# Hybrid block with PEER experts: packed weights, a reordered start and residual path, modulation products on VectorE

### Which function is being tuned?

```python
sh_a, sc_a, ga_a, sh_f, sc_f, ga_f = modulation(c, w_mod, b_mod)      # silu(c) @ w_mod + b_mod, 6 x 1024 columns
u  = modulate(rmsnorm(x, pre_mix_g), sh_a, sc_a)                      # and uc from ctx and c_ctx
rq, rk, rv, rg, dq, dk, dv, gr, gd = split_cols(u @ w_in)             # the context gives keys and values only
p_ret  = retention_out(bidir_retention(...), rg, ret_gn_g, w_br_ret)  # 4 heads
p_diff = diff_out(diff_attention_blocks(...), diff_gn_g, w_br_diff)   # 8 heads: softmax_a - lam * softmax_b
mix = (sigmoid(gr) * p_ret + sigmoid(gd) * p_diff) @ w_out
x = x + ga_a * rmsnorm(mix, post_mix_g)
f = modulate(rmsnorm(x, pre_ffn_g), sh_f, sc_f)
x = x + ga_f * rmsnorm(peer_ffn(f, ...), post_ffn_g)  # per token: 8 heads x top 16 of 128*128 experts, rows of u and v gathered
```

### Which lines change?

All weights are packed on the host into blocks in which each partition's data of one load is contiguous; one load replaces two or three of slices. At the start, the first modulation product goes ahead of the token transposes, the context tokens are loaded and treated last. In the diff stage, VectorE makes the modulation row: per part of 256 columns eight scaled additions (`ts`, then `stt`), four at the end of each attention step, and the small matmul sums the 128 partitions against `ones`; FILL loses its "m" entries and the projections their wait for the row. At the mix, ScalarE squares out of PSUM, VectorE scales by `row_ga` out of PSUM, both residual steps lose an operation, and matmuls of later mixes are cut so that the queries and scores of tiles 0 and 1 go in between. Top-k pieces of units 2 to 5 move.

```diff
-        (("t", 2), ("m", 0), ("p", 3), ("p", 4), ("t", 3)), (("t", 4), ("p", 5), ("m", 1)))
+        (("t", 2), ("p", 3), ("p", 4), ("t", 3)), (("t", 4), ("p", 5)))
...
+        def packed(w, *index):
+            lead = w
+            for i in index[:-1]:
+                lead = lead[i]
+            last = index[-1]
+            if isinstance(last, int):
+                return lead[last].rearrange("p (k n) -> p k n", k=KT)
+            return lead[bass.ds(last, 1)].rearrange("o p (k n) -> p (o k) n", k=KT)
...
         load(x_in[:, 0:NT, :], x_v, "ld_x")
+        for n in range(4):
+            load(WC[n], packed(w_mod1, n), f"w_mod1_{n}")
+            if n == 1:
+                load(dec, decays.partition_broadcast(P), "ld_dec")
+                load(lamb, lam.partition_broadcast(P), "ld_lam")
         load(x_in[:, NT:NTA, :], ctx_v, "ld_ctx")
-        for n in range(4):
-            load(WC[n], w_mod_v[:, :, n * C1:(n + 1) * C1], f"w_mod1_{n}")
         def ret_load(h, j):
-            for dst, base, width in (((0, RQ0, RDK), (RDK, RK0, RDK)), ((0, RV0, RDV),), ((0, RG0, RDV),))[j]:
-                load(slots[j][0][:, :, dst:dst + width], w_in_v[:, :, bass.ds(h * width + base, width)], f"ret_w_{j}")
+            load(slots[j][0], packed(w_ret, j, h), f"ret_w_{j}")
...
# TensorE, start
+        mod1(0)
+        for t in range(NT):
+            turn_x(t)
+        for n in range(1, 4):
+            if n >= 2:
+                pe.wait_ge(s("mod1_row"), n - 1)
+            mod1(n)
+            turn_mod1(n - 1)
+        turn_mod1(3)
+        for t in range(NT, NTA):
+            turn_x(t)
...
# TensorE, diff stage
-            if t in (0, 3):
-                pe.wait_ge(s("d_row"), 2 * h + 1 + (1 if t else 0))
...
-        def mod(h, u):
-            pe.wait_ge(s("mod_w"), 32 * h + 16 * u + 16)
-            pe.wait_ge(s("d_tfree"), 6 * h + 3 * u + 4)
-            vector_product(ps[:, 7 - u, :], slice(0, G1), lambda k: mod_w[:, k, :])\
-                .then_inc(s("mod_used"), 1)
         def turn_mod(h):
-            pe.wait_ge(s("d_row"), 2 * h + 3)
+            pe.wait_ge(s("d_row"), h + 1)
...
-                          mod_row[:, j * P:(j + 1) * P], of_group, start=True, stop=True)
+                                 mod_row[:, j * P:(j + 1) * P], ones[:, 0:2], start=True, stop=True)
+            last.then_inc(s("mod_turned"), 1)
...
# VectorE, diff stage (fill_d)
-                elif kind == "m":
-                    dve.wait_ge(s("mod_used"), 2 * h + u + 1)
-                    cp(mod_row[:, u * G1:(u + 1) * G1], ps[:, 7 - u, 0:G1]).then_inc(s("d_row"), 1)
+            u, first = step // 2, step % 2 * 4
+            row = mod_row[:, u * G1:(u + 1) * G1]
+            if step == 0:
+                dve.wait_ge(s("mod_turned"), h + 1)
+            if first:
+                dve.drain()
+            else:
+                dve.wait_ge(s("mod_w"), 32 * h + 16 * u + 16)
+            for k in range(first, first + 4):
+                if k == 0:
+                    last = ts(row, mod_w[:, 0, :], csil[:, 0, 0:1], None, ALU.mult)
+                else:
+                    if k > first:
+                        dve.drain()
+                    last = stt(row, mod_w[:, k, :], csil[:, k, 0:1], row, ALU.mult, ALU.add)
+            if first:
+                last.then_inc(s("mod_used"), 1)
+            if step == 3:
+                dve.drain()
+                dve.sem_inc(s("d_row"), 1)
...
# TensorE, mix
-        for i in range(3):
-            mix(i)
+        mix(0)
+        mix(1)
         keys_of(0, 6)
-        queries_of_tile(0)
-        for i in range(3, 6):
-            mix(i)
-        queries_of_tile(1)
-        mix(6)
+        mix(2, 0, 6)
+        turn_f(0)
+        mix(2, 6)
+        tile_queries(0)
+        mix(3, 0, 1)
+        tile_scores(0)
+        mix(3, 1)
+        mix(4)
+        mix(5)
+        turn_f(1)
+        mix(6, 0, 2)
+        tile_queries(1)
+        mix(6, 2, 3)
+        tile_scores(1)
...
# VectorE, residuals
+        def mix_scale(i):
+            t, n = MIX[i]
+            dve.wait_ge(s("mix_summed"), i + 1)
+            half = slice(n * 512, (n + 1) * 512)
+            tt(f_sb[:, t, half], ps[:, 4 + i % 2, :], row_ga[:, half], ALU.mult).then_inc(s("mix_scaled"), 1)
...
-            stt(f_sb[:, t, :], f_sb[:, t, :], rstd[:, t:t + 1], row_ga, ALU.mult, ALU.mult)
-            dve.drain()
-            tt(x1[:, t, :], x1[:, t, :], f_sb[:, t, :], ALU.add).then_inc(s("x1_ready"), 1)
+            stt(x1[:, t, :], f_sb[:, t, :], rstd[:, t:t + 1], x1[:, t, :], ALU.mult, ALU.add).then_inc(s("x1_ready"), 1)
+            dve.drain()
+            tt(f_sb[:, t, :], x1[:, t, :], row_af, ALU.mult)
...
-            stt(f_sb[:, t, :], x1[:, t, :], rstd[:, 4 + t:5 + t], row_af, ALU.mult, ALU.mult)
-            dve.drain()
-            tt(f_sb[:, t, :], f_sb[:, t, :], row_bf, ALU.add).then_inc(s("f_ready"), 1)
+            stt(f_sb[:, t, :], f_sb[:, t, :], rstd[:, 4 + t:5 + t], row_bf, ALU.mult, ALU.add).then_inc(s("f_ready"), 1)
```

More of the change, by code:

```diff
@@ L82 @@
 FILL = ((("p", 0), ("p", 1), ("t", 0)), (("p", 2), ("t", 1)),
-        (("t", 2), ("m", 0), ("p", 3), ("p", 4), ("t", 3)), (("t", 4), ("p", 5), ("m", 1)))
+        (("t", 2), ("p", 3), ("p", 4), ("t", 3)), (("t", 4), ("p", 5)))
+TOPKS = [(((), (), (), ())), (((), (), ((3, 0), (3, 1)), ((3, 2), (3, 3)))), (((), (), (), ((4, 0), (4, 1)))),
+         ((((4, 2), (4, 3)), ((5, 0), (5, 1)), ((5, 2),), ((5, 3),)))]
+TOPKS += [tuple(((n + 2, g),) for g in range(4)) for n in range(4, UNITS - 2)] + [((),) * 6] * 2
 def shape_constants():
@@ L105, in shape_constants, with pieces, build @@
     return small.astype(np.float32), dist.astype(np.float32), rope.astype(np.float32)
-def build(nc, x, ctx, c_pair, w_mod, rows, w_in, decays, lam, w_br_ret, w_br_diff, w_out,
+def pieces(w, starts, width):
+    return np.stack([w[:, :, c:c + width].reshape(P, -1) for c in starts])
+def build(nc, x, ctx, c_pair, w_mod1, w_mod2, rows, w_ret, w_diff, w_gate, decays, lam, w_branch, w_out,
           w_q, keys, peer_uv, small, dist, rope, out, debug=None):
@@ L376, in _ @@
                 sp.wait_ge(s("gate_split"), n - 1)
-            load(gate_raw[n % 2], w_in_v[:, :, n * G1 + GR0:(n + 1) * G1 + GR0], f"gate_w_{n % 2}")
+            load(gate_raw[n % 2], packed(w_gate, n), f"gate_w_{n % 2}")
         for n in range(8):
@@ L382, in _ @@
                 sp.wait_ge(s("br_split"), n - 1)
-            load(branch_raw[n % 2], br_v[n % 2][:, :, n // 2 * G1:(n // 2 + 1) * G1], f"br_w_{n % 2}")
+            load(branch_raw[n % 2], packed(w_branch, n), f"br_w_{n % 2}")
         load(x1, x_v, "ld_x2")
@@ L424, in slot_product, with turn_x @@
             return product3(out_ap, t, lambda k: slots[n][2][:, k, :], lambda k: slots[n][1][:, k, :], src)
-        pe.wait_ge(s("ld_small"), 16)
-        for t in range(NTA):
+        def turn_x(t):
             pe.wait_ge(s("xn_ready"), t + 1)
@@ L448, in turn_mod1 @@
             last.then_inc(s("mod1_turned"), 1)
[L450 to L454, removed]
+        pe.wait_ge(s("ld_small"), 16)
+        pe.wait_ge(s("ld_rows"), 16)
+        pe.transpose(ps[:, 4, 0:NROWS], rowsT[0:NROWS, :], small_t[0:NROWS, 0:NROWS]).then_inc(s("rows_turned"), 1)
+        pe.wait_ge(s("csil_ready"), 1)
+        mod1(0)
[6 more added lines that the diff above has]
+            turn_mod1(n - 1)
         turn_mod1(3)
+        for t in range(NT, NTA):
+            turn_x(t)
         with pe.Fori(0, RH // 2) as i:
@@ L463, in turn @@
                     pe.wait_ge(s("r_tfree"), 6 * h + t + 1)
+                    if t == 1 and b == 0:
+                        pe.wait_ge(s("xt_act"), NTA)
+                        pe.wait_ge(s("xt_dve"), NTA)
                     if t == 1:
@@ L686, in queries_of_tile, with tile_scores @@
             for a in range(2):
-                product(ps[:, 2 + a, 0:P], lambda k: wq_t[:, k, a * P:(a + 1) * P],
+                product(ps[:, (2 if t < 2 else 4) + a, 0:P], lambda k: wq_t[:, k, a * P:(a + 1) * P],
                         lambda k: fT[:, k, t * P:(t + 1) * P]).then_inc(s("q_proj"), 1)
-            if t in (1, 2):
+        def tile_scores(t):
+            if t >= 1:
                 pe.wait_ge(s("topk_done"), t)
@@ L695, in queries_of_tile, with mix @@
             last.then_inc(s("scored"), 1)
-        def mix(i):
+        def mix(i, first=0, end=KT):
             t, n = MIX[i]
-            if i >= 2:
-                pe.wait_ge(s("mix_out"), i - 1)
-            else:
+            if first == 0 and i >= 2:
+                pe.wait_ge(s("mix_scaled"), i - 1)
+            elif first == 0:
                 pe.wait_ge(s(f"out_w_{n}"), 16)
-            product(ps[:, 4 + i % 2, :], lambda k: mT[:, k, t * P:(t + 1) * P],
-                    lambda k: WC[n][:, k, :]).then_inc(s("mix"), 1)
+            for k in range(first, end):
+                last = pe.matmul(ps[:, 4 + i % 2, :], mT[:, k, t * P:(t + 1) * P], WC[n][:, k, :],
```

(186 more changed lines are left out.)

80 lines of the change are left out of this document (31 added, 49 removed).

### What does the profiler show before the change?

How to read it: one execution, slowest core, us unless ns; L and a number is a source line. 1 busy time by engine, 2 the same in 40 slices (tenths; PEclk the granted TensorE clock), 3 DMA queues, 4 the chain that set the end, 5 groups by cost and what they waited for, 6 DMA issues and landing times.

```text
span 2335.4 us, 24154 instructions
## 1 busy us (share of the span) xinstructions
PE 2001.0 (86%) x8169; PEld 1240.9 (53%) x8169; DVE 1363.0 (58%) x3068; ACT 598.3 (26%) x1421; POOL 809.5 (35%) x586
## 2 busy tenths in 40 slices
PE   4999989999977999899888797797898887888876
PEld 2788878777867999454333343343343333333332
DVE  4322224444447353377776776767767767777766
ACT  5111123333333231242221221222222221221223
POOL 0222232211122333134444444444444444444442
PEclk8999999999989999999999899999898998998998
DMA  8111123222221133389999999999999999999997
GB/s 297 51 41 54 35 75 107 63 81 65 79 73 55 36 109 109 111 355 375 421 418 420 421 408 421 422 395 422 419 392 421 413 407 422 408 407 422 421 421 297
DMA packets 168701, 628.76 MB, mean 269 GB/s; under 512 B 10176, under 2 KB 95008, under 8 KB 102944
## 3 DMA queue, kind: packets, MB, share of 16 engines
q0 software_dynamic: 73728, 536.90, 55.7%
q1 hardware_dynamic: 94880, 90.71, 12.2%
HBM read 625.48 MB, written 2.10 MB: 269 GB/s over the span
## 4 chain that ended last, share of the span: by engine, by line
PE 52%; DMA 29%; DVE 12%; ACT 2%; issue 2%; DVEq 2%; POOL 0%; SPq 0%; ACTq 0%
PE ps L747 14%; DMA region_ab<-in_peer_uv,wring 11%; PE ps L404 10%; DMA work<-in_peer_uv,wring 10%; PE ps L411 7%; PE ps L413 7%; PE ps L412 7%; DMA wring<-in_peer_uv,wring 5%; PE ps L548 2%; DMA region_u<-in_peer_uv,wring 2%; DVE stat L1246 1%; PE ps L575 1%; DVE region_ab L1451 1%; DVE work L1451 1%; PE ps L496 1%
## 5 line engine op out<-in xcount | busy, mean ns | idle before, releaser
L1528 POOL DMA_INDIRECT work<-in_peer_uv,wring x188 | 219.3, 1166 | 339.0 <-PE ps L747 261.9
L1528 POOL DMA_INDIRECT region_ab<-in_peer_uv,wring x186 | 214.4, 1153 | 259.2 <-PE ps L747 243.7
L1451 DVE CUSTOM_DVE_ANT_0 work<-work,region_z 128x1024 f32<-128x1024 f32 x188 | 228.2, 1224 | 125.1 <-DMA work<-in_peer_uv,wring 118.3
L1451 DVE CUSTOM_DVE_ANT_0 region_ab<-region_ab,region_z 128x1024 f32<-128x1024 f32 x186 | 225.3, 1224 | 115.9 <-DMA region_ab<-in_peer_uv,wring 109.1
L747 PE MATMUL ps<-work,wring 128*128 128x512 f32 x380 | 188.7, 646 | 41.4 <-ACT wring L776 41.4
L747 PE MATMUL ps<-region_ab,wring 128*128 128x512 f32 x364 | 177.8, 637 | 40.1 <-ACT wring L776 40.1
L776 ACT ACTIVATE wring<-wring 128x4 f32<-128x4 f32 (+2 forms) x162 | 33.6, 207 | 696.2 <-DVE wring L1451 695.6
L747 PE MATMUL ps<-region_ab,tables 128*128 128x512 f32 x380 | 181.0, 622 | 35.4 <-ACT tables L776 35.3
L747 PE MATMUL ps<-work,tables 128*128 128x512 f32 x372 | 175.5, 617 | 33.3 <-ACT tables L776 33.2
L411 PE MATMUL ps<-w_slots,u_hi 128*128 128x256 f32 (+1 forms) x416 | 146.1, 351 | 25.4 <-ACTq L821 12.3
L747 PEld LDWEIGHTS ps<-work,wring 128*128 128x128 f32 x380 | 77.5, 208 | 148.9 <-issue 118.3
(11 more groups left out here) (252 smaller groups left out, 3965.8 us busy)
## 6 DMA issues: line engine op xcount, KB each, us to landing
region_z<-in_w_mod SPq DMA_DIRECT2D x16, 1024.0 KB, 5.6
wring<-in_w_in SPq DMA_DIRECT2D x20, 512.0 KB, 6.8
region_z<-in_w_in SPq DMA_DIRECT2D x8, 1024.0 KB, 5.4
wring<-in_w_q SPq DMA_DIRECT2D x8, 1024.0 KB, 6.7
tables<-in_w_in SPq DMA_DIRECT2D x12, 512.0 KB, 7.5
wring<-in_w_mod SPq DMA_DIRECT2D x2, 2048.0 KB, 20.9
wring<-in_w_in SPq DMA_DIRECT2D x4, 1024.0 KB, 8.5
region_o<-in_w_in SPq DMA_DIRECT2D x4, 1024.0 KB, 5.4
```

The lines of the kernel that those rows point to most:

```text
L1451: dve.tensor_tensor_reduce(rows, rows, f_sb[:, t, :], 1.0, 0.0, ALU.mult, ALU.add, dots[:, b, e:e + 1]).then_inc(s("dots_done"), 1)
L1528: pool.indirect_dma_start(out=slot[i % NSLOTS], out_offset=None, in_=peer_uv[:, :], in_offset=bass.IndirectOffsetOnAxis(ap=idxs[:, n % NT, ...
```

### What were the times without the change?

| | before |
|---|---|
| time, median of 3 (range) | 2336.01 us (2334.54 to 2338.24) |
| the profiled execution: time / span | 2337.19 us / 2335.4 us |
| busy TensorE / VectorE / ScalarE / GpSimd | 86% / 58% / 26% / 35% |
| TensorE and VectorE busy, 350 to 700 us | 315.50 and 163.42 of 350 us |
| DMA share 0 to 116 / 350 to 700 / 1060 to 2300 us | 0.50 / 0.26 / 1.00 |
| software DMA queue (gathers) | 536.90 MB in 55.7% of 16 engines' span |
| hardware DMA queue (weights, tokens) | 90.71 MB in 12.2%, 94880 packets |

### What was expected?

Three stretches ahead of the experts bound the gathers' start, TensorE bounding the diff stage; the DMA-bound stretch (1060 to 2300 us) only shifts. Sum: 24 + 11 + 5 + 5 = 45 us off 2336, 2291 us, range 2266 to 2318.

### What happened to the run time?

The kernel needs nearly the same time, 0.28% more.

| | before | after |
|---|---|---|
| time, median of 6 (range) | 2337.56 us (2334.54 to 2340.75) | 2344.41 us (2341.75 to 2348.06) |
| the profiled execution: time / span | 2337.19 / 2335.4 us | 2342.36 / 2340.6 us |
| first scores of the retention stage | 112.5 us | 111.2 us |
| last attention transposes of the diff stage | 719.7 us | 719.0 us |
| last transposes ahead of the mix | 936.2 us | 936.3 us |

The change made the kernel a little slower: ratio 1.0028, 95% interval 1.0017 to 1.0038. The lower part of the table comes from the two traces and shows where: the start gained 1.3 us, the diff stage nothing, the entry to the experts 6 us more, and the gathers then gave back 11.4 us.

The account below looks back on a forecast made before the run.

Parts of the forecast that it names:

- Diff stage, forecast -24 us: Diff stage, bound by TensorE: 30 us saved on TensorE, 6 us taken back for VectorE's delay, -24 us.
- most of the delay stays hidden: Diff stage: additions, 1.5 to 1.8 us per attention step, mostly hidden behind 7 us or more of TensorE work.
- took 6 us back: Diff stage: 6 us allowed for steps where the delay shows or GpSimd's splits lengthen the additions.
- 30 us of TensorE's own savings: Diff stage: modulation products off TensorE, 16 us, and waits for VectorE's row copy, 6.4 and 8.0 us: 30 us.
- strongest way to the other side: Attention steps: additions beside GpSimd's splits make VectorE the bound, 64 us lost, 2355 us; chance of slower 0.05.
- forecast price of an addition: Diff stage: 0.34 us per 256-column addition, estimated from a 768-column operation at 1.02 us; 44 us for 128.
- Start, forecast -11 us: Start: first retention weights land about 10 us earlier than 42 us, and what follows with them: -11 us.
- what follows with them: Start: work after the first retention weights moves earlier along with their landing, about 10 us; term -11 us.
- Entry, forecast -5 us: Entry to the experts: table load, two VectorE passes, a copy and half a square leave tile 0's path: -5 us.
- Fewer gaps among the first units: First expert units: fewer gaps, together with fuller packets of query weights among the gathers: -5 us.
- fuller packets among the gathers: Expert entry: fuller packets of the query weights among the gathers, sharing one -5 us term with fewer gaps.

### Why was the prediction wrong?

The forecast took 45 us off, to 2291 us; the kernel took 2344.41 us against 2337.56, 0.28% more (ratio 1.0017 to 1.0038).

**Diff stage, forecast -24 us, measured none. This is the largest miss and the main cause that nothing was gained.** The step that failed is that "most of the delay stays hidden", of the additions that VectorE makes between the attention steps: it priced each addition by its columns, as if VectorE were alone, and took 6 us back for all else, the lengthening by GpSimd's splits among it. GpSimd subtracts the next head's weights in two instructions of 3.5 us while VectorE works on its additions, and an addition that needs 0.35 to 0.49 us alone then lasted up to 3.57 us. That was 7 us of subtractions in one attention step of five of the eight heads and one subtraction in a sixth; 11 additions were held, about 34.5 us in all. The maxima start later, and TensorE waited 38.9 us for the combined probabilities, where it had waited 9.3 us. With these subtractions left out, and as many products on TensorE, the additions all took 0.34 to 0.49 us, the waits fell to 8.8 us, and the changed kernel took 2305.63 us; the kernel before without them took 2332.09 us against 2340.26 us with them. From the last retention scores to the last attention transposes the subtractions cost 39 us in the changed kernel (416.9 against 377.9) and 6 us before (416.4 against 410.2); without them the move of the products to VectorE saves 32 us there. That VectorE's operations were held thus ate about 33 us (39 less 6) of a gain of 32 us. The forecast's 30 us of TensorE's own savings were right in size. Its strongest way to the other side named this lengthening, but spread it over all 32 steps at 2 us and gave it a small chance; the overlap could be seen ahead, since GpSimd's subtractions ran in the same attention step before, where VectorE happened to have little but reads of PSUM and operations on one or two columns. One of these was held there too, in six heads, 1.3 to 1.9 us instead of 0.22, which is about the 6 us that the subtractions cost before.

The forecast price of an addition was also low: 0.34 us by columns alone, 0.485 us measured. Two sizes give a fixed part: (1019 - 485) ns over 512 columns is 1.04 ns each, and 218 ns remain. With the subtractions left out, this cost nothing that shows: the waits were 8.8 us, and 7.4 us in the kernel before with the same part left out.

A wait costs more than its own length. Chain of waits, kernel after, 560 to 622 us: six transposes after a wait for VectorE, and six that followed other work:

```profile
567.70 1.51 PE ps L595 x6
...
580.77 0.66 PE ps L595 x6
```

The first ran at the lower of the clock's two levels, 1.2 against 2.4 GHz: the granted clock was 0.50 from 566.0 to 569.3 us, after TensorE had sat idle for 5.4 us, and 1.00 from 580.7 to 581.5 us. From the last retention scores to the last attention transposes the granted clock was 0.94, and 0.97 without the subtractions, and TensorE's busy time for the same 2237 matmuls fell from 356.7 to 346.0 us. So the 39 us are 28 us less idle time and 11 us less busy time; how much of the 11 the clock makes wasn't separated.

**Start, forecast -11 us, measured -1.3 us.** The projections did begin earlier, at 49.7 instead of 57.5 us. The step that failed is that the earlier weights bring forward "what follows with them". Chain of waits at the start, kernel before and then after:

```profile
42.18 1.92 ACT w_slots L776
```

```profile
5.93 29.77 DMA region_ab<-in_ctx
38.02 1.28 ACT L815
39.61 1.81 ACT w_slots L815
```

The change loads the context tokens last. They land at 35.7 us, and ScalarE, in order, squares them and loads a table before it splits the retention weights, which it begins only 2.6 us earlier than before. VectorE then scales and splits all tokens, now with two copies of the context tokens (1.28 us) in between, and comes to the mask operations at 62.92 instead of 63.95 us; the first rotations stand behind these, and TensorE waited 9.4 us for them after its first projections, where it had waited 4.2 us. One of the mask operations takes 4.78 us beside GpSimd's first subtraction instead of 0.55 us, but it took 4.88 us in the kernel before: a cost of both, so not where the forecast gain went. With GpSimd's first split of retention weights put behind the masks, the first scores came 5.8 us earlier still, and the kernel took 2337.78 us, level with before (ratio 0.9982 to 1.0010).

**Entry, forecast -5 us, measured -6.3 us from the last transposes to the first gather: right in size. Fewer gaps among the first units, forecast -5 us: wrong in sign, +11.4 us.** The table load and the VectorE passes left the path of the first token tile, whose transposes began at 957.75 instead of 962.48 us. The last mix product was moved behind the first unit's weighted sum; ScalarE's square of it and three table loads of 1.28 us then stand ahead of the second unit's weights, no slot for gathered rows came free for 15.3 us, and GpSimd issued no gathers, which bound the rest of the kernel (DMA share 1.00 from 1060 to 2300 us). With the old order of the whole entry put back, and all else as changed, the kernel took 2336.73 us (ratio to before 0.9969 to 1.0001), and first gather to end took 1352.4 instead of 1365.6 us. The pieces went back together; that the last mix matters most of them is read from the timelines, and no run separates it.

**Packing.** Weights in contiguous blocks cut the packets of the hardware queue from 94880 to 13920, and their time from 12.2% to 10.3% of the span. It wasn't tried alone. With the old entry and all else changed, first gather to end was 1.8 us shorter than before, where the forecast had fuller packets among the gathers as part of 5 us; between the start and the entry TensorE's waits, before as after, were for other engines, not for loads.

So the slowdown itself comes from the entry, and the missing gain from VectorE's additions being held beside GpSimd's subtractions. A kernel with the old entry, the later first split and no meeting of subtractions and additions wasn't tried.

### What carries over to other kernels?

Before work is moved to VectorE, lay GpSimd's timeline over the place where it will stand: an addition or scaling out of SBUF, like those held here, that meets a long GpSimd instruction is priced at that instruction's end, not at its own length. Moving GpSimd's work to another step only helps if no such operation stands there: with the subtractions moved two attention steps on, they met other additions, and the kernel took 2356.41 us. An earlier start of a stage that is bound by transfers is worth its time only if the stage is then fed without gaps; compare the first-to-last span of the bounding transfers, not just their first. On an engine that works in order, follow a moved piece to what now stands behind it.

### What did the runs show of the hardware?

Beside a GpSimd subtraction, VectorE's additions and scalings of 256 to 640 columns out of SBUF were held, and even a SCALAR_TENSOR_TENSOR on a single column was, but not every operation in SBUF. Kernel before, beside a subtraction from 599.67 to 603.17 us:

```profile
600.48 0.15 DVE L1249 TENSOR_SCALAR stat<-stat 128x1 f32<-128x1 f32 x1
601.69 0.17 DVE L1253 RECIPROCAL stat<-stat 128x2 f32<-128x2 f32 x1 [1.06 <-ACT work L776]
601.93 1.26 DVE L1255 SCALAR_TENSOR_TENSOR stat<-stat 128x1 f32<-128x1 f32 x1
```

The last takes 0.22 us elsewhere, and ends with the subtraction; the other two are as long as elsewhere. VectorE's reductions out of PSUM were not held (0.96 us in either place). GpSimd's conversions hold too: a mask operation of 0.69 us took 2.35 us beside one of 1.89 us. A table load of ScalarE took 1.28 us here (mean of 92). The Trainium skill's page "ScalarE: Activation LUTs", section "What ACT_TABLE_LOAD costs", gives about 1283 ns for the load and 1380 ns for a drain, 2.66 us for every switch. The trace agrees on the load (1283 ns) but not on the switch, and the measurement decides: at 1054.73 us a load began 0.07 us after the operation ahead of it ended, and the next began 0.02 us after the load, 1.37 us in all.
